# A residual network's down projection with seven block products in place of eight

## The chip, the cores and the metric

The kernel runs on one core of a Trainium2 chip. The metric is device time in microseconds for one launch, lower is better. All weights and inputs start in HBM, and the result is written back there.

## What is computed

Two blocks of a network on 256 tokens of width 2048, all in float32. The first block is a pooling layer and a sparse attention layer, the second an attention layer with three kinds of heads and a gated feed-forward layer. The change touches the last step alone:

```python
x = x + jnp.einsum('bse,ed->bsd', y, w_o[l])
h = rmsnorm_2(x, ffn_norm[l])
g = causal_dwconv(jnp.einsum('bsd,df->bsf', h, w_gate[l]), conv_w[l], conv_b[l])
u = jnp.einsum('bsd,df->bsf', h, w_up[l])
x = x + jnp.einsum('bsf,fd->bsd', jax.nn.silu(g) * u, w_down[l])
return rmsnorm_2(x, final_norm)
```

`w_down` has 5632 rows (44 tiles of 128) and 2048 columns (4 blocks of 512); the tokens are two tiles of 128.

## The kernel before

**Three matmuls for one product.** To keep float32 precision each operand is kept as a high part in a rounded format and a low part (what is left). A product of a 128x128 tile with 128x512 is three matmuls (lines 716 to 718): high by high, high by low, low by high.

**Weight units.** All weights come as a stream of 691 units of at most 128x1024 (512 KB) that run through four engines. SP loads a unit into one of NS = 4 slots of `ST` (line 3027), when the unit four places before has been split. ScalarE writes the high part into one of NR = 3 slots of `W` (`split`, line 1253), when PE has finished the unit three places before (semaphore `units`). VectorE writes the low part (`split`, line 1910; semaphore `wl`). PE waits for `wl` before the first matmul of a unit. ScalarE, VectorE and SP each go through the units in order. Their other work is laid between the splits by generators: `nxt` makes one step (a tick) of every generator that runs, then one split; the splits run three units ahead of the ticks, so the tick that is counted k comes in front of the split of unit k + 3.

**Down projection** (`Plan.down`, `down`, line 706). The feed-forward layer runs in two halves: 12 gate and up blocks, then the down projection over the first 24 row tiles; 10 blocks, then the other 20. In each half, for each of the 4 column blocks n, PE goes through the row tiles two at a time: a unit holds two row tiles by 512 columns, for both token tiles, so 12 matmuls. Column blocks use `PSS` (n even) and `PST` (n odd), one bank for each token tile. After each column block VectorE adds the two banks into `OT` (`add_down`, line 2640), which holds x itself: in the first half it is put there by 16 transposes for each block (`flip`, line 2629). In the second half ScalarE squares each finished block (`square_out`), and GpSimd multiplies it by the final gain (line 3005). The last three units hold one token tile's matmuls (6 for a unit); the other token tile's follow as `last_columns`, in two halves of 256 columns. `finish` then makes the norm.

**Work beside it.** At the start of a down projection VectorE still turns the last up block (`turns`, line 2001: four ticks of four transposes) and multiplies four tiles of the hidden activation (`HH`, line 2477); ScalarE writes their high parts into `HID` (line 1672) and GpSimd the low parts (`hidden`, line 2892). GpSimd has nothing else to do in the first half's down projection.

## Time and profile before

| | us |
|---|---|
| median of 3 runs | 1994.98 (1994.73 to 1996.5) |
| span of the profiled execution | 1993.4 |
| down projection, first half (48 units) | 130.56 |
| gate and up blocks of the second half | 217.77 |
| down projection, second half, up to the last columns | 104.79 |
| last columns and final norm | 12.22 |

The span runs from the first to the last instruction; the measured time has about 1.6 us around it. The stage times are cut at the starts of PE's first matmuls of each stage. A busy PE in a profile is a PE with a matmul under way; as they are pipelined (each is 389 ns long in the records, and the next begins before it ends), the distance between two starts tells what one costs.

### The profile page before, as it was taken

What the parts mean: (1) busy time and instruction counts of PE and PEld (TensorE: products, weight loads), DVE (VectorE), ACT (ScalarE), POOL (GpSimd) and SP (SyncE); (2) the same over time, 40 slices, a digit from 0 to 9 for tenths busy, and PEclk for the clock granted to TensorE, in tenths of its full rate; (3) what the DMA queues carried; (4) which work ended last, traced back from release to release, by engine and by line L of the source; (5) the groups of instructions that cost most, each with busy time, mean ns of one, the idle gap of its engine ahead of it and who ended that gap; (6) DMA issues with size and microseconds to landing.
All of it is one profiled execution on the core that took longest, in us unless ns stands there. A gap on an engine that the chain in (4) does not pass through costs nothing.

```text
span 1993.4 us, 26947 instructions
## 1 busy us (share of the span) xinstructions
PE 1983.1 (99%) x10228; PEld 1689.0 (85%) x10228; DVE 1544.2 (77%) x2292; ACT 1067.4 (54%) x1625; POOL 404.5 (20%) x381
## 2 busy tenths in 40 slices
PE   9999999999999999999999999999999999999998
PEld 8888888888888888888788888888888888888887
DVE  6876778788798666867777678689899776889954
ACT  7744544467534554654555555455555434555544
POOL 0015543300000444430222235200000000000121
PEclk9999999999999999999999999999999999999999
DMA  9664666567655334565444445655555655555564
GB/s 359 213 198 150 192 185 198 190 210 244 219 172 170 126 117 134 185 218 185 166 162 155 148 155 188 208 190 197 194 190 190 203 196 185 196 191 191 191 205 153
DMA packets 103506, 374.80 MB, mean 188 GB/s; under 512 B 11696, under 2 KB 13136, under 8 KB 102864
## 3 DMA queue, kind: packets, MB, share of 16 engines
q1 hardware_dynamic: 103088, 372.54, 56.3%
q8 instruction: 81, 1.33, 0.3%
q10 hardware_dynamic: 288, 0.52, 0.1%
q14 instruction: 49, 0.40, 0.1%
HBM read 370.92 MB, written 2.10 MB: 187 GB/s over the span
## 4 chain that ended last, share of the span: by engine, by line
PE 98%; DVE 1%; DMA 0%; ACT 0%; issue 0%; ACTq 0%; SPq 0%
PE psg L601 25%; PE psg L602 13%; PE psg L686 9%; PE psg L688 9%; PE psg L687 9%; PE pss L686 4%; PE pss L688 4%; PE pss L687 4%; PE pss L717 2%; PE pss L716 2%; PE pss L718 2%; PE pst L718 2%; PE pst L716 2%; PE pst L717 2%; PE pst L873 1%; PE psg L662 1%
## 5 line engine op out<-in xcount | busy, mean ns | idle before, releaser
L1253 ACT ACTIVATE s_w<-s_stage 128x1024 fp32r<-128x1024 f32 x689 | 724.0, 1053 | 648.6 <-PE psg L602 288.2
L1910 DVE TENSOR_TENSOR s_w<-s_stage,s_w 128x1024 fp32r<-128x1024 f32 x689 | 855.9, 1244 | 269.0 <-ACT s_w L1253 264.7
L601 PE MATMUL psg<-s_rh,s_w 128*128 128x512 f32 x1216 | 427.4, 393 | 0.3 <-DVE s_w L1910 0.3
L601 PE MATMUL psg<-s_ry,s_w 128*128 128x512 f32 x1024 | 361.6, 394 | 0.0
L602 PE MATMUL psg<-s_rh,s_w 128*128 128x256 f32 x1216 | 342.7, 282 | 0.0
L602 PE MATMUL psg<-s_ry,s_w 128*128 128x256 f32 x1024 | 288.4, 282 | 0.0
L601 PEld LDWEIGHTS psg<-s_rh,s_w 128*128 128x128 f32 x1216 | 228.3, 188 | 48.8 <-issue 1.0
L686 PE MATMUL psg<-s_w,s_ry 128*128 128x512 f32 x672 | 263.9, 393 | 0.0
L688 PE MATMUL psg<-s_w,s_ry 128*128 128x512 f32 x672 | 261.7, 389 | 0.0
L687 PE MATMUL psg<-s_w,s_ry 128*128 128x512 f32 x672 | 261.6, 389 | 0.0
L602 PEld LDWEIGHTS psg<-s_rh,s_w 128*128 128x128 f32 x1216 | 229.8, 189 | 0.7
L601 PEld LDWEIGHTS psg<-s_ry,s_w 128*128 128x128 f32 x1024 | 192.3, 188 | 42.1 <-issue 2.7
L602 PEld LDWEIGHTS psg<-s_ry,s_w 128*128 128x128 f32 x1024 | 193.5, 189 | 0.1
L2892 POOL TENSOR_TENSOR s_hid<-s_hh,s_hid 128x256 fp32r<-128x256 f32 x44 | 49.9, 1134 | 581.7 <-ACT s_hid L1672 581.7
L686 PEld LDWEIGHTS psg<-s_w,s_ry 128*128 128x128 f32 x672 | 126.1, 188 | 27.7 <-issue 1.8
L688 PEld LDWEIGHTS psg<-s_w,s_ry 128*128 128x128 f32 x672 | 126.1, 188 | 26.7
L687 PEld LDWEIGHTS psg<-s_w,s_ry 128*128 128x128 f32 x672 | 126.2, 188 | 25.5
L686 PE MATMUL pss<-s_w,s_ry 128*128 128x512 f32 x352 | 137.1, 390 | 0.0
L688 PE MATMUL pss<-s_w,s_ry 128*128 128x512 f32 x352 | 137.1, 389 | 0.0
L687 PE MATMUL pss<-s_w,s_ry 128*128 128x512 f32 x352 | 137.0, 389 | 0.0
L2760 POOL TENSOR_SCALAR s_bsc<-s_bsc,s_stat 128x256 f32<-128x256 f32 (+1 forms) x56 | 46.0, 839 | 187.4 <-DVE s_stat L2355 176.1
L2001 DVE STREAM_TRANSPOSE s_gg<-s_ev 32x256 f32<-32x256 f32 x176 | 76.7, 436 | 2.9
(445 smaller groups left out, 2897.2 us busy)
## 6 DMA issues: line engine op xcount, KB each, us to landing
s_stage<-in_wo SPq DMA_DIRECT2D x96, 512.0 KB, 3.6
s_stage<-in_wg SPq DMA_DIRECT2D x88, 512.0 KB, 3.2
s_stage<-in_wu SPq DMA_DIRECT2D x88, 512.0 KB, 3.3
s_stage<-in_wd SPq DMA_DIRECT2D x88, 512.0 KB, 3.2
s_stage<-in_ain SPq DMA_DIRECT2D x64, 512.0 KB, 3.6
s_stage<-in_wkv SPq DMA_DIRECT2D x32, 512.0 KB, 4.0
s_stage<-in_bq SPq DMA_DIRECT2D x24, 512.0 KB, 3.3
s_stage<-in_bzq SPq DMA_DIRECT2D x24, 512.0 KB, 3.2
```

The costliest lines, as they stand in the source:

```text
L601: e.matmul(o, M.WH[:, r, ws], xx, start=begin, stop=False)
L602: m = e.matmul(o[:, T:2 * T], M.WL[:, r, ws], xh, start=False, stop=end)
L686: e.matmul(o[:, :], xh[:, ts], M.WH[:, r, ws], start=(k == 0), stop=False)
L687: e.matmul(o[:, :], xh[:, ts], M.WL[:, r, ws], start=False, stop=False)
L688: m = e.matmul(o[:, :], xl[:, ts], M.WH[:, r, ws], start=False, stop=(k == 15))
L716: e.matmul(o, xh[:, ts], M.WH[:, r, ws], start=(k == 0), stop=False)
L717: e.matmul(o, xh[:, ts], M.WL[:, r, ws], start=False, stop=False)
L718: m = e.matmul(o, xl[:, ts], M.WH[:, r, ws], start=False, stop=(k == nk - 1))
L1253: e.activation(M.weights(c, 0, n, shift), M.staged(c, n), ACT.Copy).then_inc(S["wh"], 1)
L1910: e.tensor_tensor(M.weights(c, 1, n, shift), M.staged(c, n), M.weights(c, 0, n, shift), ALU.subtract).then_inc(S["wl"], 1)
L2001: x = e.transpose(dst[32 * r:32 * r + 32, :, :].rearrange("p c (t q i) -> p q t c i", t=2, q=4)[:, q, :, :, :], ev[32 * q:32 * q + 32, r, ...
L2892: e.tensor_tensor(M.HID[:, 1, i, :], M.HH[j % 2][:, :], M.HID[:, 0, i, :].bitcast(F32), ALU.subtract).then_inc(S["hidl"], 1)
```

## The change

Groups of two row tiles, two column blocks and both token tiles are eight products of 128x128 by 128x512. In 15 such groups (`SEVEN`: four in each column pair of the first half, four and three in the second) they are made by seven products of sums of the operands (Winograd's form of Strassen's scheme):

- The column blocks go in pairs, row tiles outermost: units of the two blocks alternate. A group takes two loads and gives **four units**: `raw` (6 matmuls), `sum` (6, from the tile `TB`), `raw` (6) and `half` (3 matmuls, 512 columns). The groups lie apart: two plain unit pairs between them in the first half, one in the second.
- The sums of the weights are four operations of 128x512. The first two go into `TB` (the memory of `GG`), the other two overwrite parts of the loaded units. In the first half GpSimd makes all (`weight_sums`), in the second VectorE makes the first two in front of the group's first low part (`first_sums`), GpSimd the others (`last_sums`). ScalarE's split waits for them (`tee`). Both load slots are free only after the `half` unit's low part (`left`).
- The sums of the activations are made by GpSimd (`half_sums`) when the hidden tiles are, and split into `SP` by ScalarE and GpSimd; `HH` gets four buffers for two.
- Four of the seven products are added up over all groups of a column pair in `PSO` and `PSG`, the other three in the banks of the column blocks. At the end of the groups of each pair, VectorE adds them into `OT` by eight sums over seven ticks (`fold`), and ScalarE copies one bank (`sixth`).
- The transposes of x come in two runs of sixteen ticks (`flips`); the squares of the second half and GpSimd's products by the gain come later.

```diff
+SEVEN = (((1, 4, 7, 10), (1, 4, 7, 10)), ((1, 3, 5, 7), (1, 3, 5)))
+LASTK = 3
+HEADS = 4 + 12
...
     def unit(self, ap, n, shift=0):
-        self.units.append((ap, n, shift))
+        self.loads.append((ap, n))
+        self.units.append(("raw", len(self.loads) - 1, n, shift, 0))
+        self.left.append(len(self.units))
+    def seven(self, hv, q, p, a, b):
+        c, l = len(self.units), len(self.loads)
+        self.loads += [(a, 1024), (b, 1024)]
+        t = 4 * len(self.sevens)
+        self.sevens[hv, q, p] = (t, c, l, SEVEN[hv][0].index(p) + hv * len(SEVEN[0][0]))
+        self.units += [("raw", l, 1024, SHIFT, 0), ("sum", l, 1024, SHIFT, t + 2), ("raw", l + 1, 1024, SHIFT, t + 3), ("half", l, 512, SHIFT, t + 4)]
+        self.left += [c + 4, c + 4]
+        self.sums_end[hv, q] = c + 4
+        if hv:
+            self.early_sums[c] = (t, c, l)
...
     def down(self, hv):
-        for n in range(4):
-            for u in range(DOWN[hv] // 2):
-                self.unit(self.A["wd"][2 * DOWN[0] * hv + DOWN[hv] // 2 * n + u], 1024, SHIFT)
-                self.step()
-            self.end["wd", hv, n] = len(self.units)
+        kp = DOWN[hv] // 2
+        for q in range(2):
+            c = len(self.units)
+            w = [[self.A["wd"][2 * DOWN[0] * hv + kp * n + u] for u in range(kp)] for n in (2 * q, 2 * q + 1)]
+            both = kp - (LASTK if hv and q else 1)
+            for p in range(both):
+                if p in SEVEN[hv][q]:
+                    self.seven(hv, q, p, w[0][p], w[1][p])
+                else:
+                    for i in range(2):
+                        self.unit(w[i][p], 1024, SHIFT)
+            for i in range(2):
+                for p in range(both, kp):
+                    self.unit(w[i][p], 1024, SHIFT)
+                self.end["wd", hv, 2 * q + i] = len(self.units)
+            self.count[hv, q] = len(self.units) - c
...
+        self.TB = self.GG[:, :, :].rearrange("p c t -> p (c t)")
+        self.FB2 = self.UU[:, :, :].rearrange("p (a c) t -> p a (c t)", a=2)
...
+        def three_products(o, ah, al, r, ws, first, last):
+            e.matmul(o, ah, M.WH[:, r, ws], start=first, stop=False)
+            e.matmul(o, ah, M.WL[:, r, ws], start=False, stop=False)
+            return e.matmul(o, al, M.WH[:, r, ws], start=False, stop=last)
+        def seven(q, p):
+            idx, g = P.sevens[hv, q, p][3], 2 * hv + q
+            first, last = p == SEVEN[hv][q][0], p == SEVEN[hv][q][-1]
...
+            if first:
+                vacant(("o", 0))
+            r = done[0] % NR
+            w.wait_ge("wl", done[0] + 1)
+            three_products(M.PSO[0][:, :], h0[:, t0], l0[:, t0], r, w0, first, last)
+            three_products(down_bank(M, 2 * q, 0), h1[:, t0], l1[:, t0], r, w1, False, False).then_inc(S["units"], 1)
+            unit()
+            w.wait_ge("sp_lo", HEADS + idx + 1)
+            if first:
+                vacant(("o", 1), ("g", 1))
+            r = done[0] % NR
+            w.wait_ge("wl", done[0] + 1)
+            three_products(M.PSO[1][:, :], sh[0], sl[0], r, w0, first, last)
+            three_products(M.PSG[1][:, :], sh[2], sl[2], r, w1, first, last).then_inc(S["units"], 1)
+            unit()
+            if first:
+                vacant(("g", 0))
+            r = done[0] % NR
+            w.wait_ge("wl", done[0] + 1)
+            three_products(M.PSG[0][:, :], sh[1], sl[1], r, w0, first, last)
+            three_products(down_bank(M, 2 * q + 1, 0), sh[3], sl[3], r, w1, False, False).then_inc(S["units"], 1)
+            unit()
+            r = done[0] % NR
+            w.wait_ge("wl", done[0] + 1)
+            three_products(down_bank(M, 2 * q, 1), h1[:, t1], l1[:, t1], r, w0, False, False).then_inc(S["units"], 1)
+            unit()
+            if last:
+                held["o", 0] = ("fold", 8 * g + 2)
+                held["g", 0] = ("p6", g + 1)
+                held["o", 1] = ("fold", 8 * g + 4)
+                held["g", 1] = ("fold", 8 * g + 5)
...
-        _, n, shift = P.units[c]
-        w.wait_ge(f"st{c % NS}", 16 * (c // NS + 1))
+        _, l, n, shift, tee = P.units[c]
+        w.wait_ge(f"st{l % NS}", 16 * (l // NS + 1))
+        if tee:
+            w.wait_ge("tee", tee)
         if c >= NR:
             w.wait_ge("units", c - NR + 1)
-        e.activation(M.weights(c, 0, n, shift), M.staged(c, n), ACT.Copy).then_inc(S["wh"], 1)
+        e.activation(M.weights(c, 0, n, shift), M.staged(P.units[c]), ACT.Copy).then_inc(S["wh"], 1)
...
+        w.wait_ge("fold", 32 if n >= 2 else 24)
...
+    def sixth(hv, q):
+        g = 2 * hv + q
+        w.wait_ge("units", P.sums_end[hv, q])
+        w.wait_ge("ff_h", DOWN[0] + DOWN[1] * hv)
+        if g:
+            w.wait_ge("fold", 8 * g)
+        e.activation(M.FB2[:, 0, :], M.PSG[0][:, :], ACT.Copy).then_inc(S["p6"], 1)
+        yield
...
+        for q in range(2):
+            units = P.count[hv, q]
+            side.start(later(P.sums_end[hv, q] - P.end["wd", hv, 2 * q + 1] + units, sixth(hv, q)))
+            if not hv:
+                nxt(units)
+            elif q == 0:
+                nxt(10)
                 tables()
-            if hv and n < 3:
-                side.start(squares(n))
+                nxt(units - 10)
+                side.start(later(7, squares(0)))
+                side.start(later(9, squares(1)))
+            else:
+                nxt(units - LASTK)
+                side.start(squares(2))
+                nxt(LASTK)
...
+    def first_sums(t, c, l):
+        a, b, tb = M.ST[:, l % NS, :], M.ST[:, (l + 1) % NS, :], M.TB
+        for i in (l, l + 1):
+            w.wait_ge(f"st{i % NS}", 16 * (i // NS + 1))
+        w.wait_ge("ff_v", 2 * (DOWN[0] + DOWN[1]))
+        w.wait_ge("tee", t)
+        e.tensor_tensor(tb[:, 0:512], b[:, 0:512], a[:, 0:512], ALU.subtract).then_inc(S["tee"], 1)
+        e.tensor_tensor(tb[:, 512:1024], b[:, 512:1024], b[:, 0:512], ALU.subtract).then_inc(S["tee"], 1)
     def split():
         c = done[0]
-        if c >= NTOT:
+        if c >= len(P.units):
             return
         done[0] += 1
-        _, n, shift = P.units[c]
+        _, _, n, shift, _ = P.units[c]
+        if c in P.early_sums:
+            first_sums(*P.early_sums[c])
         w.wait_ge("wh", c + 1)
-        e.tensor_tensor(M.weights(c, 1, n, shift), M.staged(c, n), M.weights(c, 0, n, shift), ALU.subtract).then_inc(S["wl"], 1)
+        e.tensor_tensor(M.weights(c, 1, n, shift), M.staged(P.units[c]), M.weights(c, 0, n, shift), ALU.subtract).then_inc(S["wl"], 1)
...
+    def fold(hv, q):
+        n0, n1 = 2 * q, 2 * q + 1
+        f = [8 * (2 * hv + q)]
+        def into(t, n, src):
+            w.wait_ge(*made[t, n])
+            x = M.OT[:, t, block(n)]
+            e.tensor_tensor(x, src, x, ALU.add).then_inc(S["fold"], 1)
+            f[0] += 1
+            made[t, n] = ("fold", f[0])
+        p1, p5, p7 = M.PSO[0][:, :], M.PSO[1][:, :], M.PSG[1][:, :]
+        u2, u3 = M.FB2[:, 0, :], M.FB2[:, 1, :]
+        w.wait_ge("units", P.sums_end[hv, q])
+        into(0, n0, p1)
+        yield
+        w.wait_ge("p6", 2 * hv + q + 1)
+        e.tensor_tensor(u2, p1, u2, ALU.add).then_inc(S["fold"], 1)
+        f[0] += 1
+        two = f[0]
+        yield
+        into(0, n1, p5)
+        yield
+        into(1, n1, p5)
+        yield
+        w.wait_ge("fold", two)
+        e.tensor_tensor(u3, p7, u2, ALU.add).then_inc(S["fold"], 1)
+        f[0] += 1
+        three = f[0]
+        yield
+        into(0, n1, u2)
+        yield
+        w.wait_ge("fold", three)
+        into(1, n0, u3)
+        yield
+        into(1, n1, u3)
...
-        for n in range(4):
+        for q in range(2):
             if hv == 0:
-                side.start(flip(n) if n else later(4, flip(n)))
-            nxt(DOWN[hv] // 2)
-            if hv and n == 3:
+                side.start(later(8 if q else 4, flips(q)))
+            ends = hv and q
+            after = LASTK if ends else 1
+            units = P.count[hv, q]
+            side.start(later(P.sums_end[hv, q] - P.end["wd", hv, 2 * q + 1] + units, fold(hv, q)))
+            nxt(units - after)
+            for t in range(2):
+                add_down(hv, 2 * q, t)
+            nxt(after)
+            if ends:
                 side.drain()
-            if hv and n == 3:
                 three_sums(0)
                 three_sums(1)
-                add_down(hv, n, 0)
+                add_down(hv, 3, 0)
                 finish()
             else:
                 for t in range(2):
-                    add_down(hv, n, t)
+                    add_down(hv, 2 * q + 1, t)
...
+    def half_sums(idx):
+        k = seven_tiles()[idx]
...
+        e.tensor_tensor(s1, a[:, t1], b[:, t1], ALU.add).then_inc(S["sxs"], 1)
+        e.tensor_tensor(s3, a[:, t0], a[:, t1], ALU.subtract).then_inc(S["sxs"], 1)
...
+    def weight_sums(hv, q, p):
+        t, c, l, _ = P.sevens[hv, q, p]
+        a, b = M.ST[:, l % NS, :], M.ST[:, (l + 1) % NS, :]
+        tb = M.TB
+        if hv:
+            last_sums(t, c, a, b)
+            return
+        for i in (l, l + 1):
+            w.wait_ge(f"st{i % NS}", 16 * (i // NS + 1))
+        w.wait_ge("ff_v", 2 * (DOWN[0] + DOWN[1] * hv))
+        before = [s[1] for s in P.sevens.values() if s[0] == t - 4]
+        if before:
+            w.wait_ge("wl", before[0] + 2)
+        e.tensor_tensor(tb[:, 0:512], b[:, 0:512], a[:, 0:512], ALU.subtract).then_inc(S["tee"], 1)
+        e.tensor_tensor(tb[:, 512:1024], b[:, 512:1024], b[:, 0:512], ALU.subtract).then_inc(S["tee"], 1)
+        last_sums(t, c, a, b)
+    def last_sums(t, c, a, b):
+        tb = M.TB
+        w.wait_ge("tee", t + 2)
+        e.tensor_tensor(b[:, 0:512], tb[:, 512:1024], a[:, 0:512], ALU.add).then_inc(S["tee"], 1)
+        w.wait_ge("tee", t + 3)
+        w.wait_ge("wl", c + 1)
+        e.tensor_tensor(a[:, 512:1024], a[:, 512:1024], b[:, 0:512], ALU.subtract).then_inc(S["tee"], 1)
...
+    hidden_tiles(0, 0, 20)
+    weight_sums(0, 0, 1)
+    weight_sums(0, 0, 4)
+    hidden_tiles(0, 20, 22)
+    weight_sums(0, 0, 7)
+    hidden_tiles(0, 22, 24)
+    half_low(3)
+    weight_sums(0, 0, 10)
+    for p in SEVEN[0][1]:
+        weight_sums(0, 1, p)
+    hidden_tiles(1, 0, 16)
+    weight_sums(1, 0, 1)
+    weight_sums(1, 0, 3)
+    hidden_tiles(1, 16, 20)
+    weight_sums(1, 0, 5)
+    weight_sums(1, 0, 7)
+    for p in SEVEN[1][1]:
+        weight_sums(1, 1, p)
+    for n in range(3):
+        scaled_out(n)
...
-        ap, n, _ = P.units[c]
+        ap, n = P.loads[c]
         if c >= NS:
-            w.wait_ge("wl", c - NS + 1)
+            w.wait_ge("wl", P.left[c - NS])
         e.dma_start(M.ST[:, c % NS, 0:n], ap).then_inc(S[f"st{c % NS}"], 16)
```

## Rows read from the trace of the kernel before

**Rows 1.** The page: span, busy time of each engine, engines of the chain.
```profile
span 1993.4 us, 26947 instructions
...
PE 1983.1 (99%) x10228; PEld 1689.0 (85%) x10228; DVE 1544.2 (77%) x2292; ACT 1067.4 (54%) x1625; POOL 404.5 (20%) x381
...
PE 98%; DVE 1%; DMA 0%; ACT 0%; issue 0%; ACTq 0%; SPq 0%
```

**Rows 2.** Busy time by stage: both down projections, the blocks between, the end.
```profile
core 0: us, PE busy (x) PEld busy (x) DVE busy (x) ACT busy (x) POOL busy (x), PEclk, DMA share, GB/s
1528.06:1658.62 130.56, 130.56 (x577) 108.11 (x576) 99.99 (x140) 54.01 (x56) 2.98 (x4) 1.00 0.57 195
1658.62:1876.39 217.77, 217.77 (x962) 180.18 (x960) 185.82 (x280) 117.63 (x152) 18.55 (x16) 1.00 0.58 192
1876.39:1981.18 104.79, 104.79 (x463) 86.63 (x462) 61.51 (x72) 48.55 (x59) 15.54 (x10) 1.00 0.54 179
1981.18:1993.40 12.22, 4.47 (x37) 4.26 (x35) 5.17 (x15) 5.41 (x14) 2.81 (x2) 0.77 0.43 172
```

**Rows 3.** Timeline, end of the second half (start, length, engine, line, what).
```profile
1977.06 0.39 PE L716 MATMUL pst<-s_w,s_hid 128*128 128x512 f32 x1
...
1977.32 1.06 ACT L1253 ACTIVATE s_w<-s_stage 128x1024 fp32r<-128x1024 f32 x1 [1.66 <-PE pst L718]
...
1978.42 1.23 DVE L1910 TENSOR_TENSOR s_w<-s_stage,s_w 128x1024 fp32r<-128x1024 f32 x1 [1.49 <-ACT s_w L1253]
1978.42 0.39 PE L716 MATMUL pst<-s_w,s_hid 128*128 128x512 f32 x1
...
1979.70 0.19 PEld L716 LDWEIGHTS pst<-s_w,s_hid 128*128 128x128 f32 x1 [0.18 <-DVE s_w L1910]
...
1979.78 0.42 PE L716 MATMUL pst<-s_w,s_hid 128*128 128x512 f32 x1
```

**Rows 4.** Timeline of VectorE, start of the first half's down projection.
```profile
1530.73 1.23 DVE L1910 TENSOR_TENSOR s_w<-s_stage,s_w 128x1024 fp32r<-128x1024 f32 x1
1531.87 1.77 DVE L2001 STREAM_TRANSPOSE s_uu<-s_ev 32x256 f32<-32x256 f32 x4
1533.68 1.23 DVE L1910 TENSOR_TENSOR s_w<-s_stage,s_w 128x1024 fp32r<-128x1024 f32 x1
...
1554.91 0.89 DVE L2634 STREAM_TRANSPOSE s_ot<-s_x 32x256 f32<-32x256 f32 x2
```

**Rows 5.** Groups by form, window 1525 to 1660: operations of 512 columns reading PSUM.
```profile
L2647 DVE TENSOR_TENSOR s_ot<-pss,s_ot 128x512 f32<-128x512 f32 x4 | 2.6, 682 | 0.0
...
L1301 ACT ACTIVATE s_ev<-psg,s_rc 128x512 f32<-128x512 f32 x2 | 1.4, 691 | 0.8 <-PE psg L688 0.8
```

**Rows 6.** Timelines of VectorE and GpSimd where both work, three places.
```profile
206.91 2.52 DVE L1910 TENSOR_TENSOR s_w<-s_stage,s_w 128x1024 fp32r<-128x1024 f32 x1 [0.27 <-ACT s_w L1253]
...
205.51 2.83 POOL L2804 TENSOR_TENSOR s_rp<-s_pp,s_rp 128x768 fp32r<-128x768 f32 x1
...
265.02 2.85 DVE L1910 TENSOR_TENSOR s_w<-s_stage,s_w 128x1024 fp32r<-128x1024 f32 x1 [1.55 <-ACT s_w L1253]
...
265.01 1.78 POOL L2790 TENSOR_TENSOR s_pp<-s_pp 128x744 f32<-128x744 f32 x1
...
1934.90 1.23 DVE L1910 TENSOR_TENSOR s_w<-s_stage,s_w 128x1024 fp32r<-128x1024 f32 x1 [0.30 <-ACT s_w L1253]
...
1935.55 1.73 POOL L3005 TENSOR_TENSOR s_ot<-s_ot,s_fg 128x512 f32<-128x512 f32 x1 [22.76 <-ACT s_jk L1679]
```

**Rows 7.** DMA: issues of two windows (KB each, median us to landing); first 20 us.
```profile
s_stage<-in_wd SPq DMA_DIRECT2D x84, 512.0 KB, 3.2
...
s_stage<-in_wd SPq DMA_DIRECT2D x15, 512.0 KB, 4.3
...
0.00:20.00 20.00, 17.73 (x98) 15.91 (x99) 11.82 (x19) 13.28 (x22) 0.64 (x9) 1.00 0.91 340
```

**Rows 8.** Timeline of VectorE at the end: the last column block's first sum.
```profile
1981.38 0.69 DVE L2647 TENSOR_TENSOR s_ot<-pst,s_ot 128x512 f32<-128x512 f32 x1 [0.85 <-PE pst L718]
```

More of the change, by code:

```diff
@@ L527, in weights, with staged, half_tile @@
         return self.W[:, c % NR, part, shift:shift + n]
-    def staged(self, c, n):
-        s = self.ST[:, c % NS, 0:n]
+    def staged(self, unit):
+        kind, l, n, _, _ = unit
+        if kind == "sum":
+            return self.TB
+        if kind == "half":
+            return self.ST[:, l % NS, 512:1024]
+        s = self.ST[:, l % NS, 0:n]
         return s.rearrange("p (k c) -> p k c", k=KT) if n == KT * 36 else s
+    def half_tile(self, idx, part, i):
+        return self.SP[idx % 4][:, part, i, :]
     def hid(self, part):
@@ L541, in product, with seven_tiles @@
         return (self.PSS if bank[0] == "s" else self.PST)[:, bank[1], :]
+def seven_tiles():
+    return [DOWN[0] * hv + 2 * p for hv in range(2) for p in SEVEN[hv][0]]
 def down_bank(M, n, t):
@@ new lines, in plain @@
+        def plain(n, u):
+            if u == 0:
+                for t in range(2):
+                    vacant(("st"[n % 2], t))
+                    held["st"[n % 2], t] = ("added", 2 * (4 * hv + n) + t + 1)
+            w.wait_ge("wl", done[0] + 1)
+            products(n, u, done[0] % NR, [(kk, t) for kk in range(2) for t in range(2)]).then_inc(S["units"], 1)
+            unit()
+        kp = nk // 2
+        for q in range(2):
+            ends = hv and q
+            paired = kp - (LASTK if ends else 1)
+            for p in range(paired):
+                if p in SEVEN[hv][q]:
+                    seven(q, p)
+                else:
+                    plain(2 * q, p)
+                    plain(2 * q + 1, p)
+            for u in range(paired, kp):
+                plain(2 * q, u)
+            if not ends:
+                plain(2 * q + 1, kp - 1)
+                continue
+            c = done[0]
+            for u in range(paired, kp):
+                w.wait_ge("wl", c + u - paired + 1)
+                products(3, u, (c + u - paired) % NR, [(0, 0), (1, 0)])
+            last_columns(c)
@@ L2995, in pool_program, with hidden_tiles @@
     side.drain()
[L2996 to L3005 removed]
+    def hidden_tiles(hv, a, b):
+        tiles = seven_tiles()
+        for i in range(a, b):
+            j = DOWN[0] * hv + i
+            hidden(j, i)
+            if j - 1 in tiles:
+                half_sums(tiles.index(j - 1))
+            if j % 4 == 3 and j != 23:
+                for k in (j - 3, j - 1):
+                    if k in tiles:
+                        half_low(tiles.index(k))
+    hidden_tiles(0, 0, 20)
[18 more added lines that the diff above has]
+        scaled_out(n)
     w.wait_ge("f_dve", 9)
@@ L3098, in program @@
         P = plan(A)
-        assert len(P.units) == NTOT, len(P.units)
+        assert len(P.loads) == NLOAD, len(P.loads)
         S = Sems(nc, ctx)
```

111 lines of the change are left out of this document (64 added, 47 removed).

## The prediction, made before the change was run

> **What bounds the kernel now.** I read the busy shares and the chain first [rows 1]: PE is busy 1983.1 of 1993.4 us, and the chain that ended last is PE for 98%. So the time is the number of matmuls and PE's pauses. The stage table comes next [rows 2]: the two halves of the down projection take 130.56 us and (up to the last columns) 104.79 us, PE busy in all of both at clock 1.00. VectorE has 99.99 and 61.51 us of work there, ScalarE 54.01 and 48.55, GpSimd 2.98 and 15.54: averages that look like room. What decides is an interval, in the timeline where the second half ends [rows 3]. Matmuls start 0.2267 us apart (1977.06 to 1978.42 are six), so a plain unit of twelve lasts 2.72. The last units there hold six each, and lay bare how long a weight slot takes to come back. The unit that starts at 1977.06 frees the slot of the one before it; ScalarE's high part starts at 1977.32, VectorE's low part at 1978.42, and the first matmul on the refilled slot at 1979.78, its weight load having waited 0.18 for VectorE. From a slot's last reader to the first matmul of its next unit: 2.72 us, without slack. Between plain units two whole units (5.44) hide it, since there are NR = 3 slots.
>
> **The change, part by part.**
>
> *Removed matmuls.* 15 groups, 21 matmuls for 24: 45 x 0.2267 = **-10.2 us**.
>
> *Slot return.* Let a group's units start at 0, 1.36, 2.72 and 4.08; the plain unit behind it is due at 4.76. It needs the slot of the second unit, which ends at 2.72. 2.72 + 2.72 = 5.44: a pause of 0.68. (The third unit needs the slot freed at 0: due at 2.72, just in time.) So even an ideal group takes 5.44, exactly what 24 matmuls take now. 15 x 0.68 = **+10.2**. No row speaks against this pause, and every group is followed by a plain unit. What follows comes on top.
>
> *VectorE's ticks at the start of a half.* At both starts VectorE interleaves each low part with four transposes of the last up block, 1.77 [rows 4]. It now has four splits and four such ticks for the first group. The third split ends 3.90 us after the stage's first matmul (1531.96 less 1528.06); then 4 x 1.78 + 3 x 1.14 + 0.60 (starts of successive operations [rows 4], half of it for 512 columns) end at 15.1, so the plain unit behind the group starts near 15.2 instead of 5.44 + 5.44 = 10.88. 2 x 4.3 = **+8.7**. Below that only if the transposes hid somewhere; they are in order in front of the splits.
>
> *Transposes of x.* The change lays them over ticks 5 to 20 of the first column pair and 9 to 24 of the second, two transposes (0.89 [rows 4]) a tick, so four more groups have one before each split. Third unit's low part ends 2.5, tick 3.4, half unit 4.0, tick 4.84, next low part 6.07, matmul 6.2 instead of 5.44: 4 x 0.76 = **+3.0**.
>
> *Fold.* Each pair ends with eight sums of 512 columns on VectorE (0.68 [rows 5], reading PSUM) and one copy on ScalarE (0.69), spread over seven ticks. In plain units they hide: 1.14 + 0.6 to 1.2 of 2.72. In the first half's second pair the group's second unit waits for the fifth sum, which VectorE issues behind the third unit's low part: 2.5 + 0.69 + 0.13 = 3.3 instead of 1.36: **+2.0**, once. At the second half four plain units lie between, nothing waits.
>
> *The port of VectorE and GpSimd.* Rows 6 show that two-input operations of the two run one after the other: VectorE's low part takes 2.52 instead of 1.23 behind a GpSimd sum of 2.83 that began before it, and 2.85 behind one of 1.78; GpSimd's hold is 1.15 for 512 columns behind a low part that ended 0.58 into its 1.73, and 744 columns in 1.78 give 1.2. The change adds per group four GpSimd sums of 512 columns in the first half, two (and two by VectorE, 0.6) in the second. In the second half they meet the path each time: the block sum asks as the first low part ends, holds 1.2, the second unit's low part (1.14) follows, then the last sum (1.2) and the third low part (1.14). Two units of 1.36 become 2.34, 2 x 0.98, instead of the 0.68 above: +1.3 a group. Six groups: +7.7; two first groups with one or two holds before the first splits, 2 x 1.9; four groups under the x transposes, 0.8 each. **+14.7**. Bounds: 0, if the sums fall into gaps (a GpSimd sum that starts inside a low part left that at 1.23 [rows 6]), and 2.4 a group, +36, if two holds always lie on the path. I take the middle, from the walk.
>
> Beyond the trace: the Trainium skill, SBUF — State Buffer, section Who interferes with whom, says that a VectorE instruction with at most one SBUF input doesn't contend with GpSimd. No row here shows a PSUM sum beside a GpSimd one; by that rule five of each fold's eight sums go free, and the sum above stays as it is.
>
> *Loads.* The same number, but both slots of a group come back only at its half unit's low part, together. Landing is 3.2 us in the median, 4.3 in one stretch, and 340 GB/s [rows 7] is 1.5 us for 512 KB, so they land 3.2 and 4.7 after it. In the second half, where only two plain units lie between groups, the first sums need both: the second lands 2.6 before the group is due, sums 1.2 and low part 1.2 end 0.1 before. Just in time, +0.3 for each of five groups: **+1.5**; lateness of the first group carried into the next one's loads and splits, once in each half, for which I set a low part and its handover, 1.5 (an estimate): **+3.0**. At 4.3, +11 more.
>
> *At nothing.* HID's sums in the gate and up blocks (four sums of 128 columns and one of 512 on GpSimd, a copy on ScalarE, for eight pairs of tiles in all): GpSimd is busy 18.55 of 217.77 there; but VectorE is at 185.82 [rows 2], so the port could cost up to 4 in all. Four HH buffers remove a wait that no row shows PE paying. SP's queue is passed by no step.
>
> *Tail.* The squares of the third block now wait for the last fold and come with the last units, so VectorE's first sum of the end (1981.38 [rows 8]) follows them: 1.4 later there, of which the last columns cover a part; **+0.8**, 0 to 2.
>
> Sum: -10.2 + 10.2 + 8.7 + 3.0 + 2.0 + 14.7 + 1.5 + 3.0 + 0.8 = +33.7. The profiled span is 1993.4, its surroundings 1.6 to the median 1994.98; 1994.98 + 33.7 = **2028.7**.
>
> **Rivals.**
> *A. The pauses hide (faster).* If a slot came back in 2.0 us instead of 2.72 and VectorE's order didn't matter, PE would go from 4.76 to 4.76 and the whole 10.2 would be kept: 1985. For it: the averages of rows 2. Against: the 0.18 of rows 3, and ScalarE 1.06 + VectorE 1.23 alone are 2.29. It decides from a return below 2.04. Chance 0.05.
> *B. Only the slot return counts.* Ticks and port are hidden: -10.2 + 10.2 + tail 0.8 = 1996. Against: the four transposes in order before the splits. 0.05.
> *C. The port stays off the path.* Sums fall into gaps: without 14.7 and with half of the 3.0, 2012 (2004 to 2019). For it: the 1.23 beside 1.73 in rows 6. 0.27.
> *D. Slow loads.* Landing at 4.3 throughout adds 11 or more, 2040 (2038 to 2052). For it: GB/s of a group's bursts. 0.16.
> *E. The clock falls.* At the end, with PE mostly idle, the granted clock is 0.77 [rows 2]; in the first 20 us, with 2.3 us of pauses, it is 1.00 [rows 7]. If a tenth of the two stages' 235 us ran at 1.2 instead of 2.4 GHz, +23, 2052. The Trainium skill, TensorE: Matmul & The Clock Gate, section HAM oscillation, tells of kernels whose pauses bring the clock down; the first 20 us here speak against it. 0.02.
> That the change doesn't do what it says: the 45 matmuls are gone by the loop bounds, so no chance of its own.
>
> **How the numbers follow.** The forecast, 2029 (2019 to 2038), has 0.45. Range: 2005 to 2045, leaving out A, B, E and the ends of C and D. 0.2% (4 us) is about what a measurement of this kernel can tell from no change. Faster by more than that: A, 0.05. Within: B and a trace of C, 0.06. Slower: 0.89.
>
> **What would show it.** Right: 45 fewer 128x512 matmuls, PE pauses put down to VectorE's low parts (and to nothing else) near the groups, at least 0.68 behind each group's half unit, about 7 in the first group of each half; low parts of 2.3 us beside GpSimd sums; the stage table with 148 and 121 us for 130.56 and 104.79. Wrong: no pause behind the half unit (then the return is shorter than I read), low parts that stay at 1.23, or pauses released by DMA.

## The result: 47 us slower, and the profile after

The changed kernel takes 2042.18 us (median; 2041.3 to 2044.7), the kernel before 1995.24 in the same comparison: ratio 1.0236, interval 1.0224 to 1.0248. The forecast was 2028.7 with a range of 2005 to 2045. So sign and range held, and the sum was 13.5 us short: +33.7 forecast, +47.2 measured from the same 1994.98.

The stage table of the changed kernel, which answers [rows 2]; stages are cut at the starts of PE's first matmuls:

```profile
core 0: us, PE busy (x) PEld busy (x) DVE busy (x) ACT busy (x) POOL busy (x), PEclk, DMA share, GB/s
1528.96:1684.33 155.37, 135.16 (x554) 103.94 (x552) 124.43 (x165) 70.02 (x76) 66.10 (x41) 0.98 0.47 164
1684.33:1902.10 217.77, 217.77 (x961) 180.41 (x961) 190.36 (x288) 118.79 (x156) 34.07 (x36) 1.00 0.59 193
1902.10:2027.74 125.64, 109.96 (x442) 82.24 (x441) 105.54 (x108) 60.00 (x71) 41.73 (x22) 0.97 0.42 149
2027.74:2042.70 14.96, 4.48 (x37) 4.26 (x35) 7.49 (x24) 6.63 (x18) 5.35 (x4) 0.73 0.36 141
```

The first half grew by 24.8 us, the second by 20.9, the end by 2.7; the gate and up blocks between them by nothing, for all their new activation sums. PE, which was busy in all of both halves before, is idle for 20.2 and 15.7 us. Read VectorE beside it: busy for 124.43 of 155.37 and 105.54 of 125.64 us, where it had 99.99 and 61.51. By the profiled span the kernel lost 49.3 us; that execution was the slowest of four (2044.7), and the same code took between 153.3 and 155.4 us for the first half in two kernels, so single stages are read to 2 us and sums by medians.

PE's waits for VectorE in the two halves and at their ends (us in total, times, longest):

```profile
PE pss L762 <- DVE s_w L2061: 11.2, 10, 2.1
PE pso L790 <- DVE s_w L2061: 8.0, 9, 2.0
PE psg L790 <- DVE s_w L2061: 7.3, 12, 1.4
PE pss L762 <- DVE s_ot L2804: 3.9, 2, 2.9
PE pso L790 <- DVE s_uu L2833: 1.8, 1, 1.8
PE pss L790 <- DVE s_w L2061: 1.2, 3, 0.9
PE pst L762 <- DVE s_ot L2804: 1.1, 1, 1.1
PE pss L732 <- DVE s_ot L2804: 1.0, 1, 1.0
```

PE waits for no other engine there. L2061 are the low parts, as forecast: at line 762 of the plain unit behind a group, at 790 of a group's own units. L2833 is the fold. L2804 (`add_down`) stands nowhere in the prediction as something that PE waits for. Before, a column block had its banks to itself and the next one used the other pair; now the next column pair needs `PSS` one unit after its last use, and VectorE adds that bank into `OT` only behind the low part that waits for the same unit.

Idle time isn't all: the matmul starts at one group of the first half, with the idle time before each in brackets:

```profile
1537.84 0.47 PE L790 MATMUL pso<-s_w,s_sp 128*128 128x512 f32 x1 [1.92 <-DVE s_w L2061]
1538.15 0.40 PE L791 MATMUL pso<-s_w,s_sp 128*128 128x512 f32 x1
...
1540.82 0.50 PE L790 MATMUL psg<-s_w,s_sp 128*128 128x512 f32 x1 [1.37 <-DVE s_w L2061]
...
1543.36 0.50 PE L790 MATMUL pss<-s_w,s_hid 128*128 128x512 f32 x1 [0.88 <-DVE s_w L2061]
...
1546.44 0.79 PE L762 MATMUL pss<-s_w,s_hid 128*128 128x512 f32 x1 [2.12 <-DVE s_w L2061]
1547.03 0.63 PE L763 MATMUL pss<-s_w,s_hid 128*128 128x512 f32 x1
1547.46 0.63 PE L764 MATMUL pss<-s_w,s_hid 128*128 128x512 f32 x1
```

The second matmul behind a pause starts 0.31 to 0.34 us after the first in place of 0.2267. And behind the fourth pause matmuls start 0.43 apart, at half speed: the mean granted clock is 0.53 there (below), so most of that stretch runs at the lower of the two levels, 1.2 GHz. I call the distance of two starts less 0.2267 a gap. The gaps of the two halves sum to the growth plus the matmuls saved (24 and 21 at 0.2267): 24.8 + 5.4 = 30.2 and 20.9 + 4.8 = 25.6 us. By place, added up from the starts:

| gaps, us | first half | second half |
|---|---|---|
| first group and the plain unit behind it | 7.2 | 5.0 |
| half-speed matmuls behind that group | 1.7 | 2.5 |
| the other groups (7 and 6) | 12.6 | 14.7 |
| fold | 2.0 | 0 |
| bank sums at the changes of column pairs | 4.3 | 2.6 |
| half-speed matmuls behind those | 1.6 | 0 |

The port is seen at a group of the second half, VectorE first, then GpSimd:

```profile
1950.50 1.22 DVE L2061 TENSOR_TENSOR s_w<-s_stage,s_w 128x1024 fp32r<-128x1024 f32 x1
1951.71 2.24 DVE L2061 TENSOR_TENSOR s_w<-s_gg,s_w 128x1024 fp32r<-128x1024 f32 x1
```
```profile
1950.66 2.20 POOL L3138 TENSOR_TENSOR s_stage<-s_gg,s_stage 128x512 f32<-128x512 f32 x1 [8.22 <-DVE s_gg L2049]
1952.94 2.14 POOL L3141 TENSOR_TENSOR s_stage<-s_stage 128x512 f32<-128x512 f32 x1
```

The GpSimd sum that asks at 1950.66 waits for the low part that began before it, then holds up the next one: 2.24 for 1.22, as in [rows 6] and in the walk of the prediction.

### The profile page after: what moved, and what is told of

It reads as the page before. It is cut to its first block, busy times and chain, and to the rows that moved or that the text cites. A ratio compares the mean times of both kernels' runs of the same rounds, so it can differ in the third digit from the quotient of the medians.

```text
span 2042.7 us, 27144 instructions
## 1 busy us (share of the span) xinstructions
PE 1994.4 (98%) x10183; PEld 1682.6 (82%) x10183; DVE 1620.0 (79%) x2368; ACT 1098.7 (54%) x1667; POOL 523.7 (26%) x467
## 4 chain that ended last, share of the span: by engine, by line
PE 85%; DVE 7%; DMA 3%; POOL 2%; ACT 1%; issue 1%; SPq 0%; ACTq 0%; DVEq 0%; POOLq 0%
PE psg L647 25%; PE psg L648 13%; PE psg L732 9%; PE psg L734 8%; PE psg L733 8%; PE pss L732 4%; PE pss L734 4%; PE pss L733 4%; DVE s_w L2061 4%; DMA s_stage<-in_wd 3%; ACT s_w L1367 1%; DVE s_ot L2788 1%; PE psg L708 1%; POOL s_stage L3138 1%; POOL s_gg L3132 1%
## 5 line engine op out<-in xcount | busy, mean ns | idle before, releaser
L1367 ACT ACTIVATE s_w<-s_stage 128x1024 fp32r<-128x1024 f32 x704 | 733.5, 1044 | 626.7 <-PE psg L648 288.4
L2061 DVE TENSOR_TENSOR s_w<-s_stage,s_w 128x1024 fp32r<-128x1024 f32 x704 | 878.2, 1250 | 222.6 <-ACT s_w L1367 217.1
L3093 POOL TENSOR_TENSOR s_hid<-s_hh,s_hid 128x256 fp32r<-128x256 f32 x22 | 26.7, 1217 | 333.9 <-ACT s_hid L1786 333.9
```

Source lines behind the costliest of these rows:

```text
L1367: e.activation(M.weights(c, 0, n, shift), M.staged(P.units[c]), ACT.Copy).then_inc(S["wh"], 1)
L2061: e.tensor_tensor(M.weights(c, 1, n, shift), M.staged(P.units[c]), M.weights(c, 0, n, shift), ALU.subtract).then_inc(S["wl"], 1)
L3093: e.tensor_tensor(M.HID[:, 1, i, :], M.HH[j % 4][:, :], M.HID[:, 0, i, :].bitcast(F32), ALU.subtract).then_inc(S["hidl"], 1)
```

## The experiments

Each is the changed kernel with the edit shown. Differences are of medians against 2042.2.

**e1, tiny sums.** The four weight sums of each group cover 8 of 512 columns; the rest of them is left out.

```diff
-        e.tensor_tensor(tb[:, 0:512], b[:, 0:512], a[:, 0:512], ALU.subtract).then_inc(S["tee"], 1)
+        e.tensor_tensor(tb[:, 0:8], b[:, 0:8], a[:, 0:8], ALU.subtract).then_inc(S["tee"], 1)
...
```


> The changed kernel with its four sums of the weights in each group cut from 512 to 8 columns (on GpSimd and on VectorE; the rest of each sum is left out). Every wait and order stays. Theory A, the shared port (and the sums' own length) is 14.7 us of the loss, with some of the loads' lateness behind it: 2042 falls to about 2024 (2017 to 2030), VectorE's low parts of 2.2 us in the second half fall to 1.23, and what is left is the pause behind the half unit and the ticks. Theory B, the loads of a group that land late set the pauses and the sums only lie beside them: 2038 or more.

2024.53 (2023.85 to 2025.66), ratio 1.0146 [1.0131, 1.0161]: -17.7 us, theory A. The sums cost that much. What stays is plain to read: behind the half units of the later groups PE is idle for 0.35 to 0.52 us where no transposes of x lie between (but 1.27 at the last), 1.21 or 1.22 where they do, 1.78 at the fold.

**e6, GpSimd only writes.** Zeros over the same columns for GpSimd's weight sums (those sums are left out); waits, signals and nearly the length stay.

```diff
+    def only_write(out):
+        chain(e.memset(out, 0.0))
+        link()
+        e.memset(out, 0.0).then_inc(S["tee"], 1)
...
-        e.tensor_tensor(b[:, 0:512], tb[:, 512:1024], a[:, 0:512], ALU.add).then_inc(S["tee"], 1)
+        only_write(b[:, 0:512])
...
```


> Every weight sum that GpSimd makes (four a group in the first half, two in the second) becomes two writes of zeros over the same 512 columns, with the same waits and signals; so the sums of the weights are left out where GpSimd made them. Two writes of 512 columns take 1.04 us by the rows of before (522 ns each), a sum alone 1.27, so the chain of waits stays nearly as long, but GpSimd reads nothing from SBUF. Theory A (GpSimd's reads and VectorE's second input hold each other up): low parts near the groups fall from 2.2 to about 1.25 us, the pauses inside the groups go, and the time comes near that with tiny sums, 2024.5 plus about 2 for VectorE's own sums of the second half: 2024 to 2030. Theory B (it is the chain from the sum over ScalarE's high part to the low part, whatever GpSimd does in it): at least 2037.

2028.92 (2028.15 to 2031.54), ratio 1.017 [1.0154, 1.0185]: -13.3 us, theory A. The low parts of the `sum` units in the second half, duration in ns (min/median/max), of the changed kernel and of e6:

```profile
L2061 DVE TENSOR_TENSOR s_w<-s_gg,s_w x7: 1866/2236/2311, 1909.2 to 2001.4; 128x1024 fp32r<-128x1024 f32 x7
```
```profile
L2061 DVE TENSOR_TENSOR s_w<-s_gg,s_w x7: 1211/1226/1564, 1899.7 to 1986.2; 128x1024 fp32r<-128x1024 f32 x7
```

So of the 17.7 us of the sums, 13.3 go with GpSimd's reads, the port, and some 4 are the rest (by difference: VectorE's own sums of the second half, and waits for sums). The Trainium skill, SBUF — State Buffer, section Who interferes with whom, says that a VectorE instruction with two SBUF inputs contends with a GpSimd instruction that reads SBUF, not with one that only writes it; 2236 and 1226 ns agree.

**e3, no first groups.** Thirteen groups, without the first of each half.

```diff
-SEVEN = (((1, 4, 7, 10), (1, 4, 7, 10)), ((1, 3, 5, 7), (1, 3, 5)))
+SEVEN = (((4, 7, 10), (1, 4, 7, 10)), ((3, 5, 7), (1, 3, 5)))
...
```


> The changed kernel without the first group of each half (13 groups; these two become eight products in plain units again). Theory A, VectorE's four ticks of transposes in front of the first group's splits cost some 6 us a half beyond the 0.7 of any group: 2042 falls by 12 to 15, to 2027 to 2031. Theory B, the lateness is carried to the next group, which meets the transposes of x or late loads instead: it falls by 2 to 5 only.

2032.43 (2031.27 to 2034.38), ratio 1.0186 [1.0171, 1.0201]: -9.8 us, and with the six matmuls put back (1.4) the two groups cost 11.2. Between the theories, nearer A. That part of VectorE's lateness stays without them is the likely reason; no row here separates it.

**e2, four groups**, one for each column pair.

```diff
+SEVEN = (((10,), (10,)), ((7,), (5,)))
...
```


> The changed kernel with one group in each column pair in place of three or four (pairs 10, 10, 7 and 5), all else as it is. Theory A, a group brings nothing even far from others, since the slot comes back 2.72 us after its last reader while 2.04 us of matmuls lie between: a pause of about 0.7 us or more behind each half unit, no time gained by the four groups, and the rest of the loss is what the pairs of column blocks cost (banks, fold, tail), so 2003 to 2010. Theory B, TensorE is the bound and the lone groups gain 0.68 each: the same fixed costs less 2.7, and no pause behind the half unit.

2009.01 (2008.38 to 2010.1), ratio 1.0068 [1.0053, 1.0083]. Theory A by the time. Even these lose 13.6 us against before (1995.39 beside them), where four groups of 0.68 us save 2.7. PE is idle for 1.89, 0.90 and 1.00 us behind `add_down` there, and the end is 2.5 us longer than before. Behind three of the four half units it is idle for 0.38, 1.22 and 1.27 us, as theory A asked; behind the first it isn't, its pauses (1.85 and 0.50) lie inside the group.

**e5, the matmuls put back** into each half unit (three low by low products, 45 in all).

```diff
+            for _ in range(3):
+                e.matmul(down_bank(M, 2 * q, 1), l1[:, t1], M.WL[:, r, w0], start=False, stop=False)
```


> The changed kernel with the three matmuls that a group saves put back into its half unit (low part by low part, which adds next to nothing to the sums): 24 matmuls in every group again, 45 more in all, 10.2 us of TensorE's time. Theory A, the pause behind the half unit is the slot's way back, so that three more matmuls there only fill it: 2042 stays within 2 us, and the pauses behind the half units fall by about 0.68 each. Theory B, TensorE's count is the bound beside independent stalls: 2052.

2045.88 (2044.38 to 2045.97), ratio 1.025 [1.0233, 1.0267]: +3.7 of the 10.2 us that 45 matmuls take. Neither theory to the number: some two thirds of the time of these matmuls lay in pauses. Behind the half units the idle time did fall by about 0.7, as theory A had it (in the first half from 2.12 to 1.41, from 1.27 to 0.58 and 0.57, from 1.20 to 0.53): the three matmuls fill the slot's way back. Other units wait longer instead, one of them in the second half 1.65 us where the changed kernel had 0.02. The granted clock was 1.00 in both halves here (mean of the run 0.999, as before; 0.995 in the changed kernel).

**e10, filling the first groups.** That raised the question what the slow clock costs: 20 more matmuls in the first group of each half.

```diff
+            low_low(6, M.PSO[0][:, :], l0[:, t0], r, w0)
...
+            low_low(5, M.PSO[1][:, :], sl[0], r, w0)
...
+            low_low(3, M.PSG[0][:, :], sl[1], r, w0)
...
+            low_low(6, down_bank(M, 2 * q, 1), l1[:, t1], r, w0)
```


> The first group of each half gets 20 more matmuls (low by low products, 6, 5, 3 and 6 in its four units), 40 in all, 9.1 us of PE at 0.2267 each, about as long as the pauses that follow those units (2.07, 1.53, 1.04 and 2.29 us between matmul starts in the first half). Theory A (the pauses of the first group bring the granted clock down to 0.5 to 0.7 for some microseconds, 1.7 us in the first half and 2.5 in the second): the matmuls lie in pauses and cost nothing, the granted clock stays at 1.00, and the kernel gets faster with more work: 2036 to 2040. Theory B (the clock has nothing to do with these pauses, or VectorE's lateness is given back elsewhere): 2041 to 2044. If the slots come back too late for the filling: 2045 to 2051.

2046.05 (2043.61 to 2047.44), ratio 1.0252 [1.0238, 1.0266]: theory A falls, though the clock did stay up. The stretches to the second unit, to the plain unit behind the group, and on, of the changed kernel and of e10 (columns as in the stage table; PEclk is third from the end):

```profile
1528.96:1537.80 8.84, 6.97 (x31) 5.45 (x29) 5.18 (x9) 4.97 (x7) 5.79 (x4) 1.00 0.26 89
1537.80:1546.40 8.60, 4.23 (x15) 2.58 (x15) 8.32 (x16) 2.75 (x3) 1.04 (x1) 1.00 0.22 81
1546.40:1550.00 3.60, 3.56 (x9) 2.84 (x10) 3.52 (x7) 1.79 (x3) 0.00 (x0) 0.53 0.78 257
```
```profile
1528.00:1536.85 8.85, 8.32 (x37) 6.57 (x35) 5.19 (x9) 4.98 (x7) 5.81 (x4) 1.00 0.28 92
1536.85:1545.45 8.60, 7.42 (x29) 5.21 (x29) 8.32 (x16) 2.76 (x3) 1.04 (x1) 1.00 0.23 81
1545.45:1550.00 4.55, 4.51 (x20) 3.73 (x21) 4.45 (x8) 2.97 (x4) 0.00 (x0) 1.00 0.79 268
```

The first two stretches take 17.44 and 17.45 us, without the 20 matmuls and with them: PE doesn't set the pace, and in the second one VectorE is busy for 8.32 of 8.60. In the second half too the plain unit behind the first group starts 17.7 us into the stage in both kernels. In the first half VectorE stays busy without a named wait until 1566 in the changed kernel, so what PE loses at half speed from 1546.4 on, it would have waited for low parts. In e10 it waits for them, and longer: the units end earlier, the next loads land earlier, and GpSimd's first sum begins 23.5 us into the stage (1551.49) in place of 23.8 (1552.80), ahead of a low part and not behind it:

```profile
1551.57 2.30 DVE L2069 TENSOR_TENSOR s_w<-s_stage,s_w 128x1024 fp32r<-128x1024 f32 x1
```

The same low part took 1.22 in the changed kernel. The plain unit behind the second group starts 38.4 us into the stage for 37.1, which is 1.3 of the 3.9 us by which e10 is slower; where the rest arises isn't shown. How much of the clock's loss behind the bank sums (1.6) is covered stays open too.

**e7, bank sums earlier.** `add_down` one split earlier at three changes of column pairs; and the last fold in fewer ticks.

```diff
+                nxt(units - 2)
+                for n in (2 * q, 2 * q + 1):
+                    side.tick()
+                    for t in range(2):
+                        add_down(hv, n, t)
+                    split()
...
```


> Two edits in separate stretches. At the three changes of column pairs that end with a plain unit of each block, VectorE adds a block's banks into OT one split earlier (ahead of the low part that needs the slot of the same unit, not behind it). In the last fold three of the sums join their neighbours' ticks, so that the fold ends before the last columns. Theory A (PE's waits for the bank sums are VectorE's order alone): the waits of 3.10, 1.16, 1.15 and 1.29 us between matmul starts (idle 2.94, 1.00, 1.00, 1.13) shrink to under 0.5 each, with the slow clock behind the first of them: first half 155.4 to 150 to 152, second 125.6 to 123 to 124, and the end 15.0 to 12.2 to 13: 2031 to 2035. Theory B (VectorE is so far behind there that the next low parts wait as long in their place): halves within 1 us, only the end gains: 2039 to 2041.

2040.2 (2039.47 to 2041.62), ratio 1.0225 [1.0209, 1.024]: -2.0 us, theory B by the time. The waits for L2804, in order of time, fell from 2.94, 1.00, 1.00 and 1.13 to 0.92, 0.34, 0 and 0, but the fold's rose from 1.78 to 2.41 and a wait of 1.10 for a low part stands at the next group in the second half; the end fell by 0.6 only.

**e13, the same on tiny sums.**

```diff
-        e.tensor_tensor(tb[:, 0:512], b[:, 0:512], a[:, 0:512], ALU.subtract).then_inc(S["tee"], 1)
+        e.tensor_tensor(tb[:, 0:8], b[:, 0:8], a[:, 0:8], ALU.subtract).then_inc(S["tee"], 1)
...
+                nxt(units - 2)
+                for n in (2 * q, 2 * q + 1):
...
```


> Bank sums one split earlier and the last fold in fewer ticks, as in the earlier kernel, on top of the sums of 8 columns (the rest of the sums is left out). Against tiny sums alone, 2024.5. Theory A (PE's waits for the bank sums are VectorE's order; they were given back in the other kernel because VectorE is late there for the port's sake): the waits of 1.24, 0.54 and 1.00 us idle, 0.25 more each for the restart, go, and the end gains 0.6: 2020 to 2022. Theory B (the next low parts wait as long in their place): 2023 to 2025.

2022.95 (2020.67 to 2023.54), ratio 1.0136 [1.0122, 1.015]: -1.6 against tiny sums by medians, -2.9 by the profiled spans (2020.8 for 2023.7). Here the waits of 1.24, 0.54 and 1.00 became 0.40, 0 and 0 with nothing in their place. The median misses theory B (2023 to 2025) by 0.05 us, and the gain is no larger than the 2.0 of e7. That the waits go here without another in their place is seen in the rows alone; the times don't show it.

**e8, four weight slots** in the second half; the fourth takes over the memory of x.

```diff
-        if c >= NR:
-            w.wait_ge("units", c - NR + 1)
+        if c == C0[0] + 3:
+            w.wait_ge("flat", 16)
+        elif c >= NR:
+            w.wait_ge("units", slot_before(c) + 1)
...
```


> In the second half's down projection the weight units go through four slots in place of three (the fourth lies in the memory of x, which is free by then), and both splits run one unit further ahead. Nothing else differs. Theory A (the return of a slot is what lays the pauses bare): the plain unit behind a half unit no longer waits (gaps of 1.81, 0.65, 0.71, 0.23 and 1.44 us), and VectorE's longer low parts are covered by one more unit of 1.36 to 2.72: the second half falls from 125.6 to 117 to 121, the first stays: 2034 to 2038. Theory B (the two load slots that a group gives back together at its half unit bind instead, so the splits can't run further ahead): second half 124 to 126, 2040 to 2043.

2040.69 (2040.27 to 2042.37), ratio 1.0228 [1.0213, 1.0243]: -1.5, all of it at the end (12.91 for 14.96), where the last splits run a unit earlier. The second half took 125.78 for 125.64: theory B's time, and its cause is in the rows. A group's two loads go out behind the low part of the half unit before; VectorE's first sum, which needs both, begins as the second lands (1946.78), after an idle time of 2.72 us:

```profile
1945.50 1.06 ACT L1388 ACTIVATE s_w<-s_stage 128x1024 fp32r<-128x1024 f32 x1 [2.80 <-DMA s_stage<-in_wd]
1946.86 0.69 DVE L2071 TENSOR_TENSOR s_gg<-s_stage 128x512 f32<-128x512 f32 x1 [2.72 <-issue]
```

The first sum of the group before began at 1934.31, also as its second load landed. So a round from group to group takes 12.55 us, where PE's 45 matmuls (a group and the unit pair behind it) take 10.2. In the changed kernel the same round, from its third group to its fourth, takes 12.66.

**e9, four slots and tiny sums**, and **e12, four slots and GpSimd only writing** (with the same parts left out as in e1 and e6).

```diff
+        elif c >= NR:
+            w.wait_ge("units", slot_before(c) + 1)
...
```


> Four slots in the second half as in the other kernel, and the four weight sums of each group cut from 512 to 8 columns in both halves (the rest of the sums is left out). Against tiny sums with three slots, 2024.5. Theory A (slot return alone is left behind the half units, 0.53 us between matmul starts for each of six groups and more in the first): 2019 to 2022. Theory B (loads bind): 2023 to 2026.

> Four weight slots in the second half and, in both halves, GpSimd's weight sums replaced by writes of zeros (those sums are left out); VectorE's own two sums a group stay. Four slots alone left the second half where it was (125.78 us for 125.64), with tiny sums they took 7.7 us off it (108.43 for 116.12). Theory A (it is the port that keeps the fourth slot from being used): the second half falls from 118.99 to 111 to 114, 2020 to 2024. Theory B (VectorE's own sums, in order in front of the first split, keep it): 117 to 119, 2027 to 2029.

e9: 2015.5 (2014.55 to 2016.05), ratio 1.0099 [1.0082, 1.0116], more than theory A asked. e12: 2024.88 (2023.72 to 2026.08), ratio 1.0148 [1.0134, 1.0162], between. The second half of e1, e9 and e12:

| second half, us | three slots | four slots |
|---|---|---|
| all sums | 125.64 | 125.78 |
| GpSimd only writes | 118.99 | 114.74 |
| tiny sums | 116.12 | 108.43 |

With the sums out of the way the fourth slot is worth 7.7 us there. VectorE waits for the landing in e9 too (1.76 and 1.39 us idle before the first sums of its third and fourth group), but the round takes 9.43 us there and 10.40 in e12, near PE's 10.2. So in e8 loads, sums and port bind together, in one round: the landing says when the sums begin, and VectorE's own sums and the port say how long it is from there to the half unit's low part, which lets the next loads go. Four slots with short loads weren't run.

**e11, short loads.** The loads of both down projections bring 64 of 1024 columns; the rest of the weights is left out.

```diff
+        if c in P.short:
+            n, ap = 64, ap[:, 0:64]
...
```


> The loads of both down projections bring 64 of 1024 columns (the rest of the weights is left out), with the same queue, waits and signals, so a load lands sooner and the DMA engines are nearly idle there. Theory A (loads cost what the prediction's term said, 4.5 us, or a little less): 2037 to 2040. Theory D (slow loads, the rival of the prediction, 11 us and more): 2028 to 2033. No cost at all: 2041 to 2043.

2034.5 (2032.73 to 2035.63), ratio 1.0195 [1.0181, 1.0209]: -7.7 us, between the prediction's term and its rival D. The second half takes it all (117.91 for 125.64). The loads there, KB and median us to landing, in the changed kernel:

```profile
s_stage<-in_wd SPq DMA_DIRECT2D x35, 512.0 KB, 4.4
```

The median was 3.2 in [rows 7]. A group's two slots come free at once, and its loads go out 0.37 us apart. VectorE itself waits for them, in order in front of its first sums (us in total, times, longest):

```profile
DVE s_gg L2048 <- DMA s_stage<-in_wd: 7.5, 4, 2.1
```

In e11 that wait is gone, and the round takes 11.50 us for 12.66.

No version here beats the kernel before. Even e9, without the sums and with a slot more, needs 108.43 us for a second half that took 104.79 with 21 matmuls more.

## Why the prediction held its range and missed its sum

- *Removed matmuls*, -10.2: gone, as counted.
- *Slot return*: right where nothing else is late. In e1 the idle time behind a half unit is 0.35 to 0.52, mostly 0.37; with 0.16 by which a record (0.39) outlasts its step (0.2267) and 0.1 at the second matmul that is 0.6 to 0.8, forecast 0.68. In the changed kernel the sign that the prediction named, 0.68 or more behind each half unit, holds at eight of the fifteen; at three the gap is 0.24 to 0.65, and at four nothing waits, since the group's own low parts are late and the slot is back by then. So the term is not a cost of its own there, and the others don't simply come on top of it.
- *First groups*: ticks 8.7, their slots 1.4, port 3.8 and carried lateness 3.0 made 16.9. The gaps are 12.2, with the half-speed matmuls behind them 16.4; dropping the groups shows 11.2 (e3). So between 11.2 and 16.4, and the forecast is at the upper end. The ticks themselves were right: without the sums (e1) the plain unit behind the first half's first group starts 15.6 us into the stage, forecast 15.2; with them it is 17.5.
- *Transposes of x*, 3.0: idle 1.21 with them and mostly 0.37 without, four times in e1, 3.4. Right.
- *Fold*, 2.0: 1.78 idle, 2.0 in starts. Right.
- *Port*, 14.7: 13.3 (e6). The size was right, its split less so: forecast 5 in the first half and 9.6 in the second, seen 8.4 and 6.7 (155.37 to 146.95, 125.64 to 118.99). With the 153.3 of the same first half in e8, 8.4 is 6.4, so the first half's figure isn't firm.
- *Loads*, 4.5: 7.7 (e11), a term that was too small by 3.2. It took the landing of before, 3.2, and set the first sums just in time; the landing is 4.4, and VectorE waits 7.5 us for it in front of its first sums. Rival D had the right direction and the wrong size.
- *The other groups* together (slots 8.8, x 3.0, port 10.9, loads 1.5): 24.2 forecast, 27.3 in gaps.
- *Bank sums*, put at nothing: the step that failed. The prediction walked through every new operation, but not through the reordered use of old ones: it never asked who empties `PSS` when columns come in pairs. By place they are 6.9 us of gaps and 1.6 of half speed behind them. How much of that is a loss of its own is less sure: moving the sums gave back 2.0 with the end (e7), and other waits came up in their place. The longest, 2.94, depends on what stands before it too: with the same order of the bank sums it is 1.46 in e5, 1.75 in e10 and 1.21 in e11, where the second block's bank is waited for as well (1.04, 1.03 and 0.58).
- *Tail*, 0.8: 2.7. I let the squares be 1.4 late and partly covered; but the last three sums of the fold come behind the bank sums and end 1.5 us after PE has begun its last columns (2027.74), and the squares wait for them. VectorE's first sum of the end starts 3.4 us after that point, before it was 0.2 ([rows 8]); in e7 it is 2.8 and in e8 1.3, and the end is shorter by as much:

```profile
2026.12 1.28 DVE L2804 TENSOR_TENSOR s_ot<-pss,s_ot 128x512 f32<-128x512 f32 x2
2027.32 1.89 DVE L2814 TENSOR_TENSOR s_ot<-s_uu,s_ot 128x512 f32<-128x512 f32 x3
2030.05 0.16 DVE L2858 TENSOR_REDUCE s_fs<-s_ss 128x1 f32<-128x3 f32 x1 [0.84 <-ACT s_jk L1800]
...
2031.12 0.69 DVE L2804 TENSOR_TENSOR s_ot<-pst,s_ot 128x512 f32<-128x512 f32 x1
```

- *The clock* (rival E): I gave it 0.02 because 2.3 us of pauses left it alone in the first 20 us. It did fall at three places, behind the first groups and behind the bank wait of 2.94 us. It wasn't what E charged, though: the half-speed matmuls make 5.8 us by place, where E had 23, and behind the first groups VectorE was late anyway (e10). The Trainium skill, TensorE: Matmul & The Clock Gate, section HAM oscillation, tells of pauses that bring the clock down; the 0.53 behind 4.4 us idle in 8.6 agrees with it.

Over the profiled execution: first groups 16.4 for 16.9, the others 27.3 for 24.2, banks 8.5 for 0, end 2.7 for 0.8, fold 2.0 for 2.0, less 10.2: 46.7 for 33.7. Another 0.9 is the later start of the first half, 1.6 gaps too small to list: 49.2 of 49.3. This is a list by place and not by cause: what the experiments take out one at a time doesn't add up to it. The prediction named 148 and 121 us for the halves, where its own terms make 146.5 and 121.7; they took 155.4 and 125.6.

That 2042 lies in the range, 3 us from its end, is partly luck. It lies outside the 2019 to 2038 that had the largest chance, and the width that took it in was there for the port and for slow loads, not for the banks. It also lies in rival D's interval, though the loads account for 3.2 of the missing 13.5 us only.

## What to carry to other kernels

When an engine off the path is given more work in order, don't read its busy share: walk its order through the stretch where that work falls, and count reordered uses of old buffers (here the banks) as new work. Such costs don't add: a pause that is taken away where the same engine is late can come back at its next product. A fourth slot was worth nothing to the second half with the sums, and 7.7 us without them. And price a saving of matmuls against the weights it touches: 0.68 us of PE a group was bought with four sums of 0.68 to 1.28 us, whose reads hold up the low parts.

## What the runs showed of the hardware

- A sum of two SBUF operands of 128x512 takes GpSimd 1.28 us alone and mostly 2.1 to 2.3 beside VectorE's low parts. VectorE's sums of a PSUM bank and an SBUF tile ran beside GpSimd sums without either slowing (two in 1.28 us, as in the end, where GpSimd is idle):

```profile
1608.65 1.28 DVE L2804 TENSOR_TENSOR s_ot<-pss,s_ot 128x512 f32<-128x512 f32 x2
```
```profile
1608.59 1.28 POOL L3131 TENSOR_TENSOR s_gg<-s_stage 128x512 f32<-128x512 f32 x1 [10.46 <-DMA s_stage<-in_wd]
```

The prediction cited the Trainium skill, SBUF — State Buffer, section Who interferes with whom, for a VectorE instruction with at most one SBUF input, and had no row for it; these two agree.

- Behind a pause PE's second matmul starts 0.08 to 0.11 us late, some 45 times here, 4 to 5 us in all that no idle time shows.
- The clock fell to 0.53 behind a stretch in which PE was busy for 4.23 of 8.60 us, and stayed at 1.00 behind the same stretch with 7.42.
